# A hybrid decoder layer on eight cores: one activation table in attention, two chunks projected side by side at the start

**Profiler page.** How to read it: one execution, slowest core, us unless ns; L and a number is a source line. 1 busy time by engine, 2 the same in 40 slices (tenths; PEclk the granted TensorE clock), 3 DMA queues, 4 the chain that set the end, 5 groups by cost and what they waited for, 6 DMA issues and landing times.

```text
span 519.3 us, 6766 instructions; the slowest of 8 cores (509.6 to 519.3 us)
## 1 busy us (share of the span) xinstructions
PE 469.1 (90%) x2461; PEld 392.1 (76%) x2461; DVE 367.5 (71%) x534; ACT 295.4 (57%) x474; POOL 237.9 (46%) x224
## 2 busy tenths in 40 slices
PE   0899899999999985998987989999899799999995
PEld 0578688888887875996876868888677578788874
DVE  2647657547328896467779878879746699987885
ACT  3545343242224673485794666776575659677673
POOL 1176236445524349429295987867782400000000
PEclk9999899999999998898998999999999989999999
DMA  7956320220043799424422233244378999999971
GB/s 201 334 190 195 81 83 1 82 81 7 35 148 110 252 295 318 92 88 156 162 81 81 83 119 124 82 161 166 134 271 242 329 361 320 340 347 343 344 289 40
DMA packets 15329, 93.08 MB, mean 179 GB/s; under 512 B 1984, under 2 KB 2112, under 8 KB 5824
## 3 DMA queue, kind: packets, MB, share of 16 engines
q1 hardware_dynamic: 13824, 86.57, 48.9%
q0 software_dynamic: 1472, 6.07, 4.3%
HBM read 90.25 MB, written 0.52 MB: 175 GB/s over the span
## 4 chain that ended last, share of the span: by engine, by line
PE 53%; DVE 19%; ACT 10%; DMA 8%; issue 6%; POOL 3%; SPq 1%; DVEq 0%; ACTq 0%; POOLq 0%
PE ps L325 14%; PE ps L327 14%; PE ps L326 14%; DMA w_raw_ring<-weights 7%; DVE w_lo_ring L321 5%; ACT w_hi_ring L278 3%; PE ps L1198 2%; PE ps L1180 2%; DVE neg_max L1354 2%; PE ps L706 2%; DVE w_hi_ring L290 2%; DVE probs_T_lo_even L1258 2%; PE ps L1487 1%; DVE probs_T_lo_odd L1258 1%; DMA x_rows<-x 1%
## 5 line engine op out<-in xcount | busy, mean ns | idle before, releaser
L321 DVE TENSOR_TENSOR w_lo_ring<-w_raw_ring,w_hi_ring 128x2048 fp32r<-128x2048 f32 (+1 forms) x35 | 84.5, 2428 | 12.7 <-ACT w_hi_ring L278 12.6
L278 ACT ACTIVATE w_hi_ring<-w_raw_ring 128x2048 fp32r<-128x2048 f32 (+1 forms) x38 | 71.0, 1878 | 24.3 <-DMA w_raw_ring<-weights 24.3
L308 POOL TENSOR_TENSOR w_lo_ring<-w_raw_ring,w_hi_ring 128x1024 fp32r<-128x1024 f32 x30 | 72.2, 2419 | 0.7 <-ACT w_hi_ring L284 0.7
L325 PE MATMUL ps<-w_hi_ring,x_T_hi_odd 128*128 128x512 f32 (+2 forms) x172 | 64.7, 376 | 5.1 <-DVE w_lo_ring L321 5.1
L327 PE MATMUL ps<-w_lo_ring,x_T_hi_odd 128*128 128x512 f32 (+2 forms) x172 | 63.7, 370 | 0.0
L326 PE MATMUL ps<-w_hi_ring,x_T_lo_odd 128*128 128x512 f32 (+2 forms) x172 | 63.5, 369 | 0.0
L517 DVE SCALAR_TENSOR_TENSOR ret_state_pre<-ps,const_table,ret_state_pre 128x512 f32<-128x512 f32 x48 | 33.3, 751 | 30.8 <-PE ps L327 30.7
L325 PEld LDWEIGHTS ps<-w_hi_ring,x_T_hi_odd 128*128 128x128 f32 x172 | 32.8, 191 | 10.9 <-issue 3.7
L325 PE MATMUL ps<-w_hi_ring,x_T_hi_even 128*128 128x512 f32 x64 | 26.3, 411 | 15.5 <-DVE w_lo_ring L532 12.4
L1379 POOL TENSOR_TENSOR probs_win_cmp<-probs_win_cmp,row_weight 128x640 f32<-128x640 f32 (+1 forms) x32 | 25.1, 805 | 31.7 <-DVE row_weight L1370 31.7
L325 PE MATMUL ps<-w_hi_ring,rows_T_hi 128*128 128x512 f32 x88 | 36.5, 415 | 1.7 <-DVE rows_T_lo L1470 1.7
(11 more groups left out here) (336 smaller groups left out, 1373.4 us busy)
## 6 DMA issues: line engine op xcount, KB each, us to landing
w_raw_ring<-weights SPq DMA_DIRECT2D x52, 1024.0 KB, 7.4
w_raw_last<-weights SPq DMA_DIRECT2D x11, 1024.0 KB, 11.1
w_raw_late<-weights SPq DMA_DIRECT2D x6, 1024.0 KB, 10.2
x_rows<-x SPq DMA_DIRECT2D x8, 512.0 KB, 4.1
x_T_raw<-x_T SPq DMA_DIRECT2D x7, 512.0 KB, 6.5
w_raw_more<-weights SPq DMA_DIRECT2D x2, 1024.0 KB, 10.5
gain_rows<-gains POOLq DMA_DIRECT2D x3, 512.0 KB, 10.1
rope_tables<-rope SPq DMA_DIRECT2D x1, 1152.0 KB, 21.2
```

Source lines behind the costliest of these rows:

```text
L278: nc.scalar.activation(split_of(b)[0], raw_of(b), ACT.Copy).then_inc(block_hi, 1)
L308: done = nc.gpsimd.tensor_tensor(lo[:, at], raw_of(b)[:, at], hi[:, at].bitcast(F32), ALU.subtract)
L321: nc.vector.tensor_tensor(lo, raw_of(b), hi.bitcast(F32), ALU.subtract).then_inc(block_lo, 1)
L325: nc.tensor.matmul(out, xh_, wh_, start=first, stop=False)
```

**Starting point.**

| what | value |
|---|---|
| median of three runs | 519.47 us |
| the profiled execution: its time | 521.07 us |
| its span on the slowest core (core 5) | 519.3 us |
| spans of the eight cores | 509.6 to 519.3 us |
| TensorE busy | 469.1 us (90%) |
| VectorE busy | 367.5 us (71%) |
| ScalarE busy | 295.4 us (57%) |
| GpSimd busy | 237.9 us (46%) |
| TensorE busy, 0 to 20 us | 6.34 us |
| TensorE busy, 180 to 220 us | 32.18 us |
| TensorE busy, 260 to 300 us | 33.26 us |
| VectorE / GpSimd busy, 260 to 300 us | 33.68 / 34.57 us |

**Reference program.**

```python
h = _rmsnorm(x, g_pre_mix[l])
z = h @ w_in[l]                                   # 1024 -> 6960 columns
q_a, kv_a, ga_logit, q_r, k_r, v_r, g_r, m_logit = jnp.split(z, IN_SPLITS, axis=-1)
gates_a = jax.nn.sigmoid(ga_logit).reshape(B, S, N_HEADS_A, 3)
y_a = _nsa(q_a, kc, vc, ksl, vsl, kw, vw, gates_a, ...)   # compressed, selected, window: softmaxes of 16 heads
ret = _retention(q_r, k_r, v_r.reshape(B, S, N_HEADS_R, VAL_DIM_R))
ret = (ret - jnp.mean(ret, -1, keepdims=True)) * lax.rsqrt(jnp.var(ret, -1, keepdims=True) + EPS)
y_r = (jax.nn.silu(g_r.astype(jnp.float32)) * ret.reshape(B, S, -1)).astype(x.dtype)
m_a, m_b = jnp.split(jax.nn.sigmoid(m_logit), 2, axis=-1)
mix = (m_a * (y_a @ w_branch_a[l]) + m_b * (y_r @ w_branch_b[l])) @ w_out[l]
x = x + _rmsnorm(mix, g_post_mix[l])
h = _rmsnorm(x, g_pre_ffn[l])
f = (jax.nn.silu(h @ w_ffn_gate[l]) * (h @ w_ffn_up[l])) @ w_ffn_down[l]
x = x + _rmsnorm(f, g_post_ffn[l])
```

**Patch.**

- Order of the first blocks: retention keys (`B_KR`) come first, then `B_KV`, and the first two chunks are projected with each block in turn. The loads, splits, scalings and rope of the first two chunks are reordered to match.
- The loads of `w1` move from GpSimd's queue to SyncE's, ahead of blocks 13 and 15.
- The first four heads' query copies move from VectorE to two ScalarE copies out of the transposed queries; the split of block `B_FILL` and the copies of the masks are done earlier.
- Silu of the retention gate becomes `tanh` on ScalarE and a product and a sum on GpSimd; the merge sigmoid becomes `tanh`, with the `1 +` folded into later operations (one more GpSimd pass); the constant factors 2 are put into other scales.
- The reciprocal square root of the retention's variance, a Sqrt on ScalarE and a reciprocal on VectorE, becomes a first guess by integer shift and three Newton steps on VectorE.

```diff
+FIRST = [B_KR, B_KR + 1, B_KV, B_KV + 1]
...
+        def first_chunks_pe(pe):
+
+            for b, bank, done in ((B_KR, 3, kr_done), (B_KV, 0, kv_done)):
+                for k0, k1 in ((0, 2), (2, 4), (4, KC)):
+                    for c in range(2):
+                        if b == B_KR and k0 != 2:
+                            pe.wait_ge(x_lo, c + 1 if k0 == 0 else x_n(c))
+                        mm = project_pe(pe, ps[:, bank + c, :], *x_of(c), b, HALF, 4, k0, k1, wait=c == 0, count=False)
+                        if k1 == KC:
+                            mm.then_inc(done, 1)
+
         def stage1_pe(pe):
-            for c in range(CH):
+            first_chunks_pe(pe)
+            state_pe(pe, 0)
+            for c in range(2, CH):
...
         def stage1_sp(sp):
...
-            x_turned(0, x_part(0, True), x_first_loaded)
-            sp.dma_start(raw_of(0)[:, 0:BLOCK // 2], w_d[0, :, 0:BLOCK // 2]).then_inc(first_loaded, 16)
-            x_turned(0, x_part(0, False), xt_loaded[0])
-            sp.dma_start(raw_of(0)[:, BLOCK // 2:], w_d[0, :, BLOCK // 2:]).then_inc(raw_loaded[0], 16)
-            for b in (1, 2, 3):
-                load_sp(sp, b)
-            x_turned(1, x_part(1, False), xt_loaded[1])
+            b = FIRST[0]
+            for c in range(2):
+                at = slice(c * BLOCK // 2, (c + 1) * BLOCK // 2)
+                x_turned(c, x_part(c, True), x_first_loaded[c])
+                sp.dma_start(raw_of(b)[:, at], w_d[b, :, at]).then_inc(raw_loaded[SLOT[b]] if c else first_loaded, 16)
+            for c in range(2):
+                x_turned(c, x_part(c, False), xt_loaded[c])
+            load_sp(sp, FIRST[1])
             x_rows(0)
+            load_sp(sp, FIRST[2])
+            x_rows(1)
+            load_sp(sp, FIRST[3])
             sp.dma_start(rope[:], rope_d).then_inc(rope_loaded, 16)
-            x_rows(1)
...
+            nc.vector.tensor_scalar(lnv[:, 0, :], mv[:, :, 1], 4.0, 4.0 * EPS, ALU.mult, ALU.add).then_inc(ln_ve, 1)
+            dve.wait_ge(ln_ve, 1)
+            nc.vector.tensor_scalar(lnv[:, 1, :].bitcast(I32), lnv[:, 0, :].bitcast(I32), 1, None, ALU.arith_shift_right)\
+                .then_inc(ln_rs, 1)
+            dve.wait_ge(ln_rs, 1)
+            nc.vector.tensor_scalar(lnv[:, 2, :].bitcast(I32), lnv[:, 1, :].bitcast(I32), -1.0, float(0x5f3759df),
+                                    ALU.mult, ALU.add).then_inc(ln_rs, 1)
+
+        def newton_dve(dve, i):
+
+            v, t, r = lnv[:, 0, :], lnv[:, 1, :], lnv[:, 2, :]
+            dve.wait_ge(ln_rs, 2 + 4 * i)
+            nc.vector.tensor_tensor(t, r, r, ALU.mult).then_inc(ln_rs, 1)
+            dve.wait_ge(ln_rs, 3 + 4 * i)
+            nc.vector.tensor_tensor(t, t, v, ALU.mult).then_inc(ln_rs, 1)
+            dve.wait_ge(ln_rs, 4 + 4 * i)
+            nc.vector.tensor_scalar(t, t, -0.5, 1.5, ALU.mult, ALU.add).then_inc(ln_rs, 1)
+            dve.wait_ge(ln_rs, 5 + 4 * i)
+            nc.vector.tensor_tensor(r, r, t, ALU.mult).then_inc(ln_rs, 1)
...
         def norm_pool(pool):
 
+            pool.wait_ge(r_tanh, 1)
+            nc.gpsimd.tensor_tensor(gtanh[:], gtanh[:], glog[:], ALU.mult).then_inc(r_silu, 1)
+            pool.wait_ge(r_silu, 1)
+            nc.gpsimd.tensor_tensor(glog[:], glog[:], gtanh[:], ALU.add).then_inc(r_silu, 1)
             pool.wait_ge(ret_ln, RH)
-            pool.wait_ge(r_silu, 1)
+            pool.wait_ge(r_silu, 2)
...
-            pool.wait_ge(multiplied, n_mult(B_QA))
-            for t in range(2):
-                pool.dma_start(w1[t][:], w_d[B_W1 + t]).then_inc(w1_loaded[t], 16)
...
                 if s == NORM_AT:
-                    act.wait_ge(ln_ve, 1)
-                    nc.scalar.activation(lnv[:, 1, :], lnv[:, 0, :], ACT.Sqrt).then_inc(ln_std, 1)
                     act.wait_ge(fill_out, 2)
-                    nc.scalar.activation(glog[:], glog[:], ACT.Silu).then_inc(r_silu, 1)
+                    nc.scalar.activation(gtanh[:], glog[:], ACT.Tanh, scale=0.5).then_inc(r_tanh, 1)
...
-            nc.scalar.activation(mlog[:], mlog[:], ACT.Sigmoid).then_inc(m_sig, 1)
+            nc.scalar.activation(mlog[:], mlog[:], ACT.Tanh, scale=0.5).then_inc(m_tanh, 1)
...
+            for b in range(6, B_FILL):
+                if b in (13, 15):
+                    sp.wait_ge(multiplied, n_mult(B_QA))
+                    t = (b - 13) // 2
+                    sp.dma_start(w1[t][:], w_d[B_W1 + t]).then_inc(w1_loaded[t], 16)
+                load_sp(sp, b)
```

More of the change, by code:

```diff
@@ L15 @@
 FR = mybir.dt.float32r
+I32 = mybir.dt.int32
 ALU = mybir.AluOpType
@@ L295, in wait_hi @@
             else:
-                engine.wait_ge(block_hi, sum(e not in DVE_HI and e not in WHOLE for e in range(b + 1)))
+                engine.wait_ge(block_hi, sum(e not in DVE_HI and e not in WHOLE for e in range(place_of(b) + 1)))
         def split_pool(pool, b):
@@ L315, in wait_split @@
             else:
-                pe.wait_ge(block_lo, sum(e not in POOL_SPLITS and e not in WHOLE for e in range(b + 1)))
+                pe.wait_ge(block_lo, sum(e not in POOL_SPLITS and e not in WHOLE for e in range(place_of(b) + 1)))
         def split_dve(dve, b):
@@ L345, in layer @@
         xt_loaded, xr_loaded = [sem(f"x_T_loaded{i}") for i in range(2)], [sem(f"x_rows_loaded{i}") for i in range(2)]
-        x_first_loaded = sem("x_T_first_half_loaded")
+        x_first_loaded = [sem(f"x_T_first_half_loaded{i}") for i in range(2)]
         x_gain, x_hi, x_lo = sem("x_gained"), sem("x_hi"), sem("x_lo")
@@ L432, in rows_hi_act, with values_out_act, keys_out_act @@
             nc.scalar.activation(xsh[:], xr[:, c % 2, :], ACT.Copy).then_inc(xs_hi, 1)
+        def values_out_act(act, c):
+            act.wait_ge(kv_done, c + 1)
+            act.wait_ge(x_rstd, c + 1)
+            for dst, at in ((vs, 2 * P), (vcr, 3 * P), (rows, 0)):
+                w = 2 * P if dst is rows else P
+                done = nc.scalar.activation(dst[:, c, :], ps[:, c % 2, at:at + w], ACT.Copy, scale=rstd[:, c:c + 1])
+            done.then_inc(kv_out, 1)
+        def keys_out_act(act, c):
+            act.wait_ge(kr_done, c + 1)
+            act.wait_ge(x_ks, c + 1)
+            if c >= 2:
+                act.wait_ge(kp_lo, c - 1)
+            for h in range(RH):
+                at = slice(h * P, (h + 1) * P)
+                nc.scalar.activation(key_rows(c)[:, at], ps[:, 3 + c % 2, at], ACT.Copy,
+                                     scale=kscale[:, c, h:h + 1]).then_inc(kr_out, 1)
         def stage1_act(act):
+            b = FIRST[0]
             act.wait_ge(gains_loaded, 16)
@@ L446, in stage1_act @@
+            x_hi_act(act, 1, first=True)
+            act.wait_ge(raw_loaded[SLOT[b]], 16)
+            nc.scalar.activation(split_of(b)[0][:, BLOCK // 2:], raw_of(b)[:, BLOCK // 2:], ACT.Copy).then_inc(block_hi, 1)
+            for c in range(2):
+                x_hi_act(act, c)
+            split_act(act, FIRST[1])
             x_sq_act(act, 0)
             x_rms_act(act, 0)
-            for c in range(CH):
-                if 1 <= c < OWN:
+            split_act(act, FIRST[2])
+            keys_out_act(act, 0)
@@ L450, in stage1_act @@
+            x_sq_act(act, 1)
+            x_rms_act(act, 1)
+            split_act(act, FIRST[3])
+            keys_out_act(act, 1)
+            rows_hi_act(act, 0)
+            keys_hi_act(act, 0)
+            values_out_act(act, 0)
+            for c in range(1, CH):
+                if c < OWN:
                     x_hi_act(act, c + 1)
                     x_sq_act(act, c + 1)
[L452 to L456, removed]
@@ L457, in stage1_act @@
-                done.then_inc(kv_out, 1)
-                if c == 0:
-                    x_sq_act(act, c + 1)
+                values_out_act(act, c)
                 if c < OWN:
                     x_rms_act(act, c + 1)
-                act.wait_ge(kr_done, c + 1)
-                act.wait_ge(x_ks, c + 1)
                 if c >= 2:
[L465 to L469, removed]
+                    keys_out_act(act, c)
@@ L483, in x_lo_dve @@
         def x_lo_dve(dve, c, first=False):
-            dve.wait_ge(x_hi, 1 if first else x_n(c))
+            dve.wait_ge(x_hi, c + 1 if first else x_n(c))
             xh, xl = x_of(c)
@@ L594, in stage1_pool, with values_roped, keys_roped @@
             pool.wait_ge(gains_loaded, 16)
-            x_gain_pool(pool, 0, first=True)
-            x_gain_pool(pool, 0)
-            x_gain_pool(pool, 1)
+            for first in (True, False):
+                for c in range(2):
+                    x_gain_pool(pool, c, first)
             pool.wait_ge(rope_loaded, 16)
-            for c in range(CH):
-                if 1 <= c < OWN:
-                    x_gain_pool(pool, c + 1)
+            def values_roped(c):
                 pool.wait_ge(kv_out, c + 1)
-                if c >= 1:
-                    pool.wait_ge(kr_roped, c)
+                pool.wait_ge(kr_roped, max(c, 2))
```

(15 more changed lines are left out.)

151 lines of the change are left out of this document (71 added, 80 removed).

**After the run.** The kernel now needs 1.6% more time.

The kernel with the change takes 527.97 us (median of 6 runs, 524.67 to 529.32); the kernel before took 519.62 us beside it (6 runs, 517.31 to 519.97). The ratio is 1.0164, 95% interval 1.0129 to 1.0200: 8.4 us slower, where 9 us faster was forecast. In some executions the cores of one die show a lower granted clock and take longer than the others, so the medians here are of all executions and the ratios with their intervals only of those without this.

The account below looks back on a forecast made before the run. The prediction took TensorE as the bound (469.1 of 519.3 us busy), so removed idle time counts: 2.5 + 4.5 + 1.5 + 0.5 = 9 us, from 519.5 to 510.5 us, range 505.5 to 517.5 us.

Parts of the forecast that it names:

- The start gains 2.5 us: Start: two chunks per weight block remove TensorE's waits of 1.23 and 1.43 us for the next block's low part; about 2.5 us.
- The w1 loads gain 4.5 us in the middle: Middle: compression weights issued by SyncE land before 200 us, removing most of TensorE's 5.68 us wait; 4.5 us gained.
- Attention gains 1.5 us as three table loads go: Attention: three ScalarE table loads (3.8 us) go, against two GpSimd passes and some fourteen tiny VectorE instructions; 1.5 us gained.
- The merge gate gains 0.5 us: Merge gate: its table load goes too, but GpSimd gets another pass behind it; 0.5 us gained.
- The way to the other side: Attention: GpSimd passes (4.8 us), small VectorE instructions and late loads outweigh later gains; near 523 us; slower by over 0.5%: 0.07.
- late retention value blocks: Part of the slower case: the reordered loads make the retention value blocks late; no size of its own.

**Why the prediction was wrong.**

Forecast were 510.5 us (9 us gained) from four terms; the kernel takes 527.97 us against 519.62.

**The main cause.** Some VectorE instructions on SBUF tensors (a tensor_tensor with both inputs there, a tensor_scalar on four columns or more, the conversion of a weight block) wait here until a GpSimd instruction beside them ends, and the change puts sixteen small ones beside GpSimd's work. Fourteen of them are the first guess and three Newton steps for the retention's deviation, in attention: 12.5 us in all, though the same instructions take 0.15 to 0.17 us each when GpSimd stands still. The probabilities' low parts come behind them on VectorE, and TensorE waits 3.88 and 3.26 us for those. The other two scale the gates just ahead of the scores. On the slowest core they took 3.58 and 3.92 us instead of 0.19 and 0.24 us, and TensorE waits 6.66 us there; on four of the cores only the second was long and the wait was 2.2 us. Holding GpSimd's splits back until the gates are done, with one added wait, took 6.9 us off the kernel (540.35 to 533.46 us). Taking the small chain and two GpSimd passes out as well, and putting the old square root and Silu back, took off another 8.5 us, to 524.99 us (median of the three of its four executions that took 523.91 to 528.48 us; the fourth took 549.27). On that chip the kernel before took 532.61 us. So the change lost 15.4 us in these two places, gained 7.6 us elsewhere, and ended 7.7 us slower. The part in attention splits into 5.4 us for the chain and 2.4 us for the GpSimd passes. Each came out alone from the stretch between the first probabilities x values and the first turned row (65.1 us to 59.7 and to 62.7), both together brought it to the 57.3 us of the kernel before, and the chain added to the kernel before raised it by the same 5.4 us (medians of the cores; up to three of them lie 1.5 us off). These prices include a slower TensorE: of the 7.8 us, 5.1 are idle time and 2.7 the same matmuls at a granted clock of 0.92 instead of 0.97 in the mean.

The page "SBUF — State Buffer" of the Trainium skill, section "Who interferes with whom", has this rule: a VectorE instruction with two SBUF inputs contends with a GpSimd instruction that reads SBUF, tensor_scalar, copy and cast in their two-port mode as well, and one with at most one SBUF input outside those modes does not. The traces agree: 2.27 against 0.16 us for two SBUF inputs of four columns, while the probabilities' low part, with one input in SBUF and one in PSUM, took 0.68 to 0.69 us for 512 columns beside GpSimd and without it, and the reciprocal of the gates 0.45 us in either case.

**"The start gains 2.5 us"**: mis-sized. The key projections ended 1.4 us sooner, in the median of cores that lie 4 to 5 us apart. The two waits went, but the second block's low part brought one of 2.57 us at 22.49 us. Why it comes there was not tried.

**"The w1 loads gain 4.5 us in the middle"**: too large, in part right for another reason, and then lost. At the first product of the retention's queries and keys, 7 to 10 us behind the compression product's start, the gain was 2.9 us over the 1.4 us of the start. The wait for the weights (5.68 us on the slowest core, 2 to 7 us on the others) went, but two of 1.7 us came, and the compression product started only 0.7 us sooner than the start explains. Most of the rest was clock: behind the idle time the product had run at a mean granted clock of 0.57 and taken 6.53 us, now it took 3.73 us at 1.00 (medians of the cores: 5.5 and 3.7 us). The sum also took a gain at 206 us for one at the end. The scores behind it waited for VectorE's gates instructions, and these for GpSimd's splits, which had moved ahead of them. By the change's text the earlier split of the block before them did that; it was not put back alone. With that order mended, the two stretches from the end of the key projections to the first probabilities x values are together 7.8 us shorter than before (75.5 against 83.3 us, traced on different chips), more than was forecast. About 2.5 us of that is a wait of TensorE between the first scores and the first probabilities x values, for a weight split of VectorE that took 6.00 us beside GpSimd's; how much of the rest belongs to the loads and how much to the query copies was not separated.

**"Attention gains 1.5 us as three table loads go"**: this step failed, in sign. The loads did go, but were worth nothing to the kernel's time: with tanh and neither of the substitutes this stretch of attention took 57.3 us, as before, and with the old tables back also 57.3 us. The instruction behind them, the first normalising one, ended with a row of GpSimd instructions in either case (277.65 us in the kernel before, 275.41 us without loads), so a sooner start turned into a longer wait, of 6.91 us. On two of the eight cores it got in after 1.6 us, and there the stretch took 55.9 us: the 1.4 us are real where that wait falls away, but the time of the slowest core does not have them.

Against this stood 7.8 us of cost, of which the prediction had named both parts and thought them smaller than what the loads save, with both engines "nearly full there". It took the passes at their own length of 2.40 us and gave the fourteen small instructions no price. VectorE was busy for 48.46 us of the stretch before and for 55.19 us with the change, and the 10 us that the small instructions took beyond their own length are waiting inside instructions, which the profile counts as busy (3.5 us of wait in the first normalising instruction went in exchange).

That the loads would all go rested on tanh sharing the exponential's table, and the section "Table sets: the hidden batching unit" of the page "ScalarE: Activation LUTs" in the Trainium skill says they share one. The trace agrees: ScalarE loads no table in attention after the change. By that page a load is about 2.7 us; the traces have 1.28 us, and the measurement decides.

**"The merge gate gains 0.5 us"**: the last stretch, from the last probabilities x values to the last hidden block, went from 122.7 to 122.4 us, with cores 2 to 4 us apart. A gain of this size can't be told from none.

**The way to the other side** was named with 523 us and a chance of 7% for slower. Of its parts the GpSimd passes were real and small (2.4 us), the small instructions were the larger cost by a mechanism it did not have, and late retention value blocks were not seen. The place ahead of the scores was missing altogether.

**What to carry to other kernels.**

Small VectorE instructions on SBUF can be long beside a busy GpSimd: price each tensor_tensor, tensor_scalar and conversion at the length of the GpSimd instruction that will run beside it (2.3 to 4.5 us here), and look at what stands behind it on VectorE. Moving such an instruction within VectorE's order may only hand the wait to its neighbour: with the fourteen in a row one step later they took 2.3 us on six cores, but a weight conversion ahead of them took 7 us instead of 1.2. When work is reordered, look at which GpSimd instructions now overlap with instructions of VectorE's chain ahead of TensorE; one wait that keeps them apart was worth 6.9 us. And a saving on one engine (the table loads) is worth the time only if no other wait ends at the same place: read what else the next instruction waits for. A wait of TensorE costs more than its length when the granted clock falls behind it: 5.1 us more idle time came with 2.7 us of slower matmuls.

**What the runs showed of the hardware.**

- A tensor_tensor or tensor_scalar of 0.15 to 0.24 us on VectorE, with all tensors in SBUF and 4 to 48 columns, took 1.7 to 4.3 us beside GpSimd's tensor_tensor. All 52 of the chain's and the gates' that took over 1 us in the first trace of the change, on its eight cores, ended within 0.06 us of the end of a GpSimd instruction. Not held up were the reciprocal on 48 columns (0.45 us), the 48 tensor_scalar on one column that weight the rows (0.195 to 0.216 us), and the low parts of the probabilities, with one input in PSUM (0.68 to 0.69 us).
- How many GpSimd instructions it waits for differs: the chain's instructions mostly got in after one (2.3 us each), but in other runs one on 128x256 waited 6.91 us through six in a row and one on 128x4 took 5.12 us, through two splits and a cast. In one and the same run, the first normalising instruction took 6.4 to 7.1 us on six cores and 1.6 us on two. What decides this stays open.
- The profile shows this wait as busy time of VectorE, with no idle time and no releaser. Here it was found by one shape having several durations.
- The 32 matmuls of the compression product took 6.53 us at a mean granted clock of 0.57, behind 5.68 us of idle time, and 3.73 us at 1.00 where that idle time was gone.
